# Weaving an SSD's input stage and chunks into the steps of an RWKV recurrence

### Which function is being tuned?

```python
f_a, xb, gb, z, xbc, dt_f, dt_b = jnp.split(h @ w_in[l], IN_SPLITS, axis=-1)
y_a, n_a = rwkv7_mixer(f_a, ...)      # 8 heads of 64, both directions
y_b, n_b = rglru_mixer(xb, gb, ...)
y_c, n_c = ssd_mixer(z, xbc, dt_f, dt_b, ...)
o = jnp.concatenate([y_a, y_b, y_c], axis=-1) @ w_out[l]

def ssd_mixer(z, xbc, dt_f, dt_b, s0, conv_w, conv_b, dt_bias, a_log, d_skip, norm_g):
    xbc = jax.nn.silu(depthwise_conv_centred(xbc, conv_w, conv_b))      # input stage
    xs, bm, cm = jnp.split(xbc, [D_C, D_C + G_C * N_C], axis=-1)
    ...
    for d, dt_raw in enumerate((dt_f, dt_b)):
        dt = jax.nn.softplus(dt_raw + dt_bias[d])                       # input stage
        yd, s_fin = ssd_chunked(orient(xh), orient(dt), a, orient(bh), orient(chh), s0[:, d])
        y = y + orient(yd)
    yg = y * jax.nn.silu(z)
    ...

def ssd_chunked(x, dt, a, bh, ch, s0):                                  # chunks of 128 tokens
    lmat = jnp.exp(jnp.where(causal, acs[..., :, None] - acs[..., None, :], -jnp.inf))
    cb = jnp.einsum('bclhn,bcshn->bhcls', cc, bc)
    y_diag = jnp.einsum('bhcls,bcshp->bclhp', cb * lmat, xd)
    chunk_states = jnp.einsum('bclhn,bhcl,bclhp->bchpn', bc, decay_states, xd)
    ...                                                                 # scan over chunks
    y_off = jnp.einsum('bclhn,bchpn,bhcl->bclhp', cc, s_prev, jnp.exp(acs))
    return (y_diag + y_off), s_fin
```

### What does the change do?

The SSD's input stage becomes a class of pieces that runs beside the two prompt steps (4 banks per direction). The sample steps are split in two runs of the same code: the first 7 with the RG-LRU and the modulation (3 banks), the last 9 with the SSD chunks (2 banks, since the chunks take four). The chunks' work is cut into 23 pieces per chunk, with single buffers for what depends on one chunk, in place of two; a chunk's output goes to DRAM (`YTOK`) and is loaded again by the outputs. Scan and outputs stay a stage of their own, now ahead of the RWKV output.

```diff
+class SsdInput:
+    PER = 5
+    PIECES = 1 + PER * (SSD_NCH + 1) + 1
...
+    def vector(self, dve):
...
+        for j in range(SSD_NCH + 1):
+            for v in range(self.PER):
...
+                if j < SSD_NCH and v < 4:
...
+                    if v == 0:
+                        dve.wait_ge(self.pads, 4)
+                        dve.wait_ge(self.par_in, 16)
+                        dve.wait_ge(self.u_in[j % 2], 32 * (j // 2 + 1))
+                        if j:
+                            dve.wait_ge(conv.sem, conv.at("xc", j - 1))
+                        conv.done(dve.tensor_scalar(cv[:, lo:lo + W], ub[:, lo - 2:lo - 2 + W], tap(0), tap(4), ALU.mult, ALU.add), "c0")
+                    elif v < 3:
+                        at(f"c{v - 1}")
+                        conv.done(dve.scalar_tensor_tensor(cv[:, lo:lo + W], ub[:, lo - 2 + v:lo - 2 + v + W], tap(v), cv[:, lo:lo + W],
+                                                           ALU.mult, ALU.add), f"c{v}")
...
+                yield
+        yield
...
+class SsdChunks:
+    PER = 23
+    PIECES = 2 + PER * NT + 1
...
+        self.tp, self.gp, self.sp = s.ps("tp", [P, 2, 512]), s.ps("gp"), s.ps("sp")
...
+    def tensor(self, pe):
...
+            for v in range(self.PER):
+                if v == 0:
+                    pe.wait_ge(self.xbc_in[c % 2], 32 * (c // 2 + 1))
+                    if c:
+                        dve_at("yb", c - 1)
+                        act_at("st1", c - 1)
...
+                    for n in range(8):
+                        pe.transpose(self.tp[:, n // 4, n % 4 * P:(n % 4 + 1) * P], self.xbc[:, c % 2, n, :], k.ident[:])
...
+                if v == 15:
+                    dve_at("xd1")
+                    act_at("bt")
+                    outputs(0)
+                if v == 17:
+                    dve_at("m3")
+                    outputs(1)
+                if v == 18:
+                    states(0)
+                if v == 20:
+                    act_at("st0")
+                    states(1)
+                yield
...
+    def vector(self, dve):
...
+                if v in (2, 4, 6, 8):
...
+                    done(dve.tensor_tensor(lm[:, hs, :], bc[:, hs, :], cols[:, hs].unsqueeze(2).broadcast_to([P, SSD_HG, P]),
+                                           ALU.subtract), f"sub{q}")
...
+                if v in (3, 5, 7, 9):
...
+                    done(dve.tensor_scalar(part, part, 0.0, None, ALU.min), f"clamp{q}")
+                if v in (10, 12, 14, 15):
...
+                    done(dve.tensor_tensor(part, part, self.g[:, q // 2, q % 2].unsqueeze(1).broadcast_to([P, SSD_HG, P]), ALU.mult), f"m{q}")
...
+SPLIT = 7
...
-def rwkv_recurrence(nc, d):
+def recurrences(nc, d):
...
-        def run(tag, chunk0, n_chunks, beside=()):
-            last_step = n_chunks - 1
+        def run(tag, chunk0, total, first_step, n_chunks, BANKS, beside):
             with ExitStack() as inner:
                 q = Scope(nc, inner, tag)
-                BANKS = 3 if beside else 4
...
-        run("rc", 0, TC // RC)
+        run("rc", 0, TC // RC, 0, TC // RC, 4, (SsdInput,))
...
-        run("rs", TC // RC, TS // RC, (Lru, Modulation))
+        first, steps = SPLIT, TS // RC
+        run("rs", TC // RC, steps, 0, first, 3, (Lru, Modulation))
+        keep = SsdState(nc, stack)
+        run("ry", TC // RC, steps, first, steps - first, 2, (lambda *where: SsdChunks(*where, keep),))
+        ssd_outputs(nc, d, keep)
...
-STAGES = (modulation, projection, rwkv_recurrence, rwkv_output, ssd, output_projection, moe, final_norm)
+STAGES = (modulation, projection, recurrences, rwkv_output, output_projection, moe, final_norm)
```

### What does the profiler show before the change?

How to read it: one execution, slowest core, us unless ns; L and a number is a source line. 1 busy time by engine, 2 the same in 40 slices (tenths; PEclk the granted TensorE clock), 3 DMA queues, 4 the chain that set the end, 5 groups by cost and what they waited for, 6 DMA issues and landing times. The chain is left out here.

```text
span 5080.8 us, 88921 instructions
## 1 busy us (share of the span) xinstructions
PE 4230.9 (83%) x38904; PEld 3348.1 (66%) x38904; DVE 2514.2 (49%) x3021; ACT 1675.1 (33%) x2028; POOL 506.4 (10%) x411
## 2 busy tenths in 40 slices
PE   4599999999879999911756999749999999999980
PEld 1599999999867777701643444447777777777760
DVE  2400154544324444436553332356666666666657
ACT  0211133333234444403232000005555555555540
POOL 0300011111101111110100000000001001010004
PEclk7699999999989999955568999859999999999995
DMA  8522233333335555325306322246888888888866
GB/s 324 191 65 65 74 117 105 116 109 116 92 106 154 159 155 158 112 108 167 83 28 234 108 83 74 93 167 238 301 294 304 292 293 295 292 298 303 294 220 256
DMA packets 604870, 894.46 MB, mean 176 GB/s; under 512 B 154739, under 2 KB 376207, under 8 KB 577983
## 3 DMA queue, kind: packets, MB, share of 16 engines
q1 hardware_dynamic: 562316, 794.86, 46.3%
q10 hardware_dynamic: 32964, 56.31, 3.3%
q0 software_dynamic: 9216, 37.75, 3.0%
HBM read 745.23 MB, written 143.58 MB: 175 GB/s over the span
## 5 line engine op out<-in xcount | busy, mean ns | idle before, releaser
L2756 DVE TENSOR_TENSOR ex_lo<-moe_raw,ex_hi 128x2048 fp32r<-128x2048 f32 x384 | 880.2, 2292 | 415.3 <-ACT ex_hi L2692 415.2
L2692 ACT ACTIVATE ex_hi<-moe_raw 128x2048 fp32r<-128x2048 f32 x384 | 735.4, 1915 | 575.5 <-PE ex_bank L2634 354.9
L794 PE MATMUL feat_acc<-proj_hH,feat_wH 128*128 128x384 f32 x2112 | 719.0, 340 | 18.4 <-DVE feat_wL L763 10.4
L794 PE MATMUL feat_acc<-proj_hH,feat_wL 128*128 128x384 f32 x2112 | 709.6, 336 | 0.0
L794 PE MATMUL feat_acc<-proj_hL,feat_wH 128*128 128x384 f32 x2112 | 709.4, 336 | 0.0
L2231 PE MATMUL op_acc<-op_w,op_yT 128*128 128x512 f32 x1152 | 497.4, 595 | 25.0 <-DMA op_w<-in_w_out 25.0
L2231 PEld LDWEIGHTS op_acc<-op_w,op_yT 128*128 128x128 f32 x1152 | 220.5, 192 | 301.3 <-issue 301.3
L794 PEld LDWEIGHTS feat_acc<-proj_hH,feat_wH 128*128 128x128 f32 x2112 | 398.6, 189 | 24.5 <-DVE feat_wL L763 10.8
L794 PEld LDWEIGHTS feat_acc<-proj_hL,feat_wH 128*128 128x128 f32 x2112 | 398.7, 189 | 0.0
L794 PEld LDWEIGHTS feat_acc<-proj_hH,feat_wL 128*128 128x128 f32 x2112 | 398.4, 189 | 0.0
L763 DVE TENSOR_TENSOR feat_wL<-proj_raw,feat_wH 128x1024 fp32r<-128x1024 f32 (+1 forms) x88 | 106.7, 1214 | 579.2 <-ACT feat_wH L731 579.0
(11 more groups left out here) (414 smaller groups left out, 6401.8 us busy)
## 6 DMA issues: line engine op xcount, KB each, us to landing
moe_raw<-in_w_gate SPq DMA_DIRECT2D x256, 512.0 KB, 6.7
moe_raw<-in_w_up SPq DMA_DIRECT2D x256, 512.0 KB, 9.0
moe_raw<-in_w_down SPq DMA_DIRECT2D x256, 512.0 KB, 6.6
md_slab<-in_w_mod SPq DMA_DIRECT2D x64, 1024.0 KB, 5.0
proj_raw<-in_w_in SPq DMA_DIRECT2D x86, 512.0 KB, 3.8
mod_slab<-in_w_mod SPq DMA_DIRECT2D x8, 4096.0 KB, 30.8
scratch_FEAT<-feat_out ACTq DMA_DIRECT2D x43, 576.0 KB
rr_feat<-scratch_RW SPq DMA_DIRECT2D x144, 128.0 KB, 3.2
```

The source lines that it names most:

```text
L794: last = pe.matmul(acc[n % 2][:, g, 0:SEG], a[:, part, t, :], b[:, k, cols], start=k == 0 and j == 0, stop=k == KT - 1 and j == 2)
L2692: act.activation(hi[:, n % NS], raw[:, n % NRAW], ACT.Copy).then_inc(hi_made, 1)
L2756: dve.tensor_tensor(lo[:, n % NS], raw[:, n % NRAW], hi[:, n % NS], ALU.subtract).then_inc(lo_made, 1)
```

### How fast was the old version?

| | |
|---|---|
| time, median of 3 | 5072.58 us |
| the profiled execution's own time | 5083.04 us |
| its span | 5080.8 us |
| TensorE busy | 4230.9 us (83%) |
| VectorE busy | 2514.2 us (49%) |
| ScalarE busy | 1675.1 us (33%) |
| GpSimd busy | 506.4 us (10%) |
| granted TensorE clock, whole span | 0.898 of full speed |
| prompt steps, first load issued | 1385.00 us |
| sample steps, first load issued | 1464.25 us |
| RWKV output, first load issued | 2168.06 us |
| SSD input stage, first load issued | 2276.93 us |
| SSD chunks, first load issued | 2370.69 us |
| last output of the last chunk | 2598.85 us |
| SSD outputs, first load issued | 2637.20 us |

### Did it help?

The edit saved 2.3% of the run time.

The changed kernel takes 4962.72 us (median of 4 runs, 4955.61 to 4968.62) against 5079.52 us for the kernel before, run beside it: ratio 0.9765, 95% interval 0.9742 to 0.9789. The profiled execution's span fell from 5080.8 to 4966.9 us, by 113.9 us.

The account below looks back on a forecast made before the run. The prediction took TensorE to bound the recurrences, with the SSD input stage on VectorE and its chunks passing between both. Its terms, -322 + 50 + 25 + 90 + 60 = -97 us, gave 4975 us, range 4900 to 5050.

Parts of the forecast that it names:

- What leaves the end, 322 us: End of the program: SSD input stage and chunks, first load to last output, leave; nothing else runs there, so -322 us.
- Prompt, +50: Prompt steps: convolution (about 62 us) and decays (some 8) go between VectorE's evictions; about 110 us instead of about 60.
- Start of the third run, +25: Sample steps: a third run of the recurrence starts empty and needs about 25 us to reach pace, as the second did.
- Chunks in the last nine steps, +90: Last nine sample steps: TensorE's chunk work, about 156 us, takes about 90 at full clock, added to full TensorE; VectorE's fits.
- RG-LRU and modulation in seven steps instead of sixteen, +60: First seven sample steps: same work in less than half the steps, waits behind 2.4 us scans, denser slab loads; +60 us.
- The rival: Last nine steps: two banks stop TensorE running ahead, chunks add 231 us, not 90; about 5160 us; slower given 0.06.

### Why was the prediction right in its sum, and where two of its terms were not?

The main cause is shown: 322 us in which only the SSD's input stage and chunks ran left the end of the program, and most of that, but not all, came back in the steps that took the work in: 42 us in the prompt, 179 us in the sample steps. With 13 us of smaller differences (-8.3 and -6.1 between the stages, +4.0 in the outputs, +1.3 at the start, -3.9 at the end) the span fell by 113.9 us, from 5080.8 to 4966.9; the time fell from 5079.52 to 4962.72 us, ratio 0.9765 (0.9742 to 0.9789). Predicted were 4975 us, with a range from 4900 to 5050.

The prediction was a sum of five terms: -322 for what leaves the end, +50 in the prompt, +25 for the start of a third run, +90 for the chunks in the last nine steps, +60 for the RG-LRU and the modulation in less than half the steps. Three held, two were wrong in opposite ways.

- **What leaves the end, 322 us.** As measured: these stages ran alone, so all of it was on the path.
- **Prompt, +50.** Measured +42.2 us (from 85.2, counted from its first load at 1379.09 us, to 127.3), for the reason given: VectorE went from 18.4 to 42.4 us in the stretch of 50 us, and TensorE from 47.5 to 32.1. The estimate put 62 us for the convolution and 8 for the decays between VectorE's evictions; while the stage ran alone VectorE was busy 60.8 us with both, so the estimate was some 9 us too high. What was not foreseen is that the stage itself became shorter. Run by itself ahead of the prompt it takes 77.1 us where it took 93.8, as its convolution starts 6.9 us after its first load instead of 27.4, no longer behind the decays. The time was then 4990.34 us: weaving the stage is worth 28 us by the times (33 in the traces) and its new form about 17.
- **Start of the third run, +25.** Measured 27.6 us (74.4 us between the state updates around it, less a step of 46.8). With the chunks taken out of the steps again that start cost 16.6 us (46.4 less 29.8); the other 11 us came with the chunks: TensorE waited 8.1 us for the load of the SSD's initial state and transposed it for 3.0 us, in the path of the recurrence.
- **Chunks in the last nine steps, +90.** Measured 9 x 17.0 = 153 us. This term was too small by 63 us. A step without a chunk takes 29.8 us with the same two banks, a step with one 46.8. TensorE's groups of a chunk take 12.65 us (55.5 + 15.5 + 13.7 + 8.7 + 5.7 + 2.1 us in eight steps, by eight), 114 us in all against the 90 estimated. About 1.15 of the 12.65 is the clock: 24 output products took 2.89 us at a clock of 1.00, which makes 46.2 us of the 55.5; at the full clock that the estimate assumed, the work is 11.5 us per chunk, 104 in all. The rest is what the term left out. Per step TensorE is 43.2 us busy, 1.6 more than a bare step's 28.9 and the chunk's 12.65, at a mean granted clock of 0.93 instead of 1.00. And it is idle 3.6 us instead of 0.85: of 28.9 idle us in eight steps 12.0 were waits for VectorE's evictions and 15.0 gaps in its own issue. 12.65 + 1.6 + 2.75 is 17.0. Over nine steps that is 104 us of work, some 25 for the lower clock (the 1.6 counted in, which no run separates) and 25 of idle time.
- **RG-LRU and modulation in seven steps instead of sixteen, +60.** Measured -3 us: with a bare step at 29.6 us they cost 222 us over sixteen steps and 219 over seven. In the last six of the seven steps, 345 us, VectorE was 177 us busy, the DMA share 0.63 and TensorE 303 us busy. Its idle time there, 42 us, is no more than the 49 us in the last fifteen of the sixteen steps before: the work only stood closer together. The step of the prediction that failed is that density itself costs.

The two errors, +63 and -63 us, have nothing to do with each other, and that they cancel is luck: the total was better than its parts. The prompt, 8 us cheaper than estimated, and the 13 us of smaller differences, which no term foresaw, are why the time fell by more than forecast.

The rival, that with two banks per direction TensorE couldn't run ahead of VectorE and each chunk would add its whole 25.7 us, with a time near 5160 us, fell: a chunk added 17.0 us, not 25.7. With the chunks taken out of the steps again, bare steps with 2, 3 and 4 banks took 29.8, 29.6 and 29.9 us. Work added to the woven steps cost 0.7 to 0.9 us per us on TensorE (output products made twice: 5009.96 us) and 0.4 to 0.45 on VectorE (clamps made four times: 4988.73 us). So TensorE does set most of these steps, but not alone: VectorE, 20.9 of 24 us busy in the first half of a step, holds back part of them. Whether more banks would shorten the woven steps, and how much of the 2.75 us of added idle time is due to the second buffers that the chunks gave up, was not tried.

A chunk became cheaper for TensorE by moving, too. By themselves the nine chunks kept it 155 us busy before, and 161 in the new form, both at a mean granted clock of 0.58; woven in, they take 114 us. The Trainium skill ("TensorE: Matmul & The Clock Gate", What's actually happening) says that the gate lets through either half of the pulses or all of them, 1.2 or 2.4 GHz. By that rule a mean of 0.58 is a stretch mostly at the lower level; the rows agree, with 0.50 while the input stage ran alone (2277 to 2370 us of the kernel before) and 1.00 in the bare steps.

### What carries over to other kernels?

Before weaving a stage into a loop, measure the bare step of the loop and the stage's work on the loop's fullest engine, at the clock that the loop has. Here a bare step of 29.8 us and 11.5 us of TensorE per chunk at full clock account for 41.3 of the 46.8 us that a step with a chunk then took; the other 5.5 us were added idle time and a lower clock, and only the woven kernel showed them. The chunks by themselves showed 17.2 us of TensorE each, at a clock of 0.58; that this comes near the 17.0 us that a chunk added is no rule. What weaving saves is the stage's time alone less its cost in the loop: the chunks' 228 us, already overlapped with each other, became 181 with the start of their run, the input stage's 77 us became 43. A rewrite inside a stage can bring half as much again (17 us here beside 33). Spreading the same woven work over sixteen steps instead of seven had brought nothing: TensorE was 92% busy in the sixteen and 88% in the seven, and VectorE and the DMA queues were not full in the seven (51% and a share of 0.63).

### What did the runs show of the hardware that was not expected?

In seven of the last eight steps TensorE's clock fell to its lower level during or right behind a short idle time, for some 3 to 11 us. Five times that was a gap of 1.7 to 3.0 us in its own issue, with no wait that the profile shows, and twice a wait of 2.7 us for VectorE. One step of the changed kernel: TensorE's timeline (start, us, instruction, idle before it), then its granted clock ahead of the gap, after it and later.

```profile
2129.56 0.33 PE L1892 MATMUL ry_bank<-ry_vT,ry_Bt 64*64 64x64 f32 x4 [2.11 <-issue]
...
2132.27 5.38 PE L1381 MATMUL chunk_tp<-chunk_xd,chunk_lm 128*128 128x64 f32 x24
...
2140.97 2.89 PE L1381 MATMUL chunk_tp<-chunk_xd,chunk_lm 128*128 128x64 f32 x24
```

```profile
2127.00:2129.50 2.50, 0.45 (x16) 0.31 (x12) 1.63 (x3) 0.00 (x0) 0.00 (x0) 1.00 0.49 144
...
2131.00:2141.00 10.00, 10.00 (x115) 9.70 (x111) 3.12 (x5) 1.15 (x3) 0.00 (x0) 0.52 0.01 2
2141.00:2152.00 11.00, 11.00 (x202) 9.18 (x202) 1.78 (x4) 2.85 (x8) 0.00 (x0) 1.00 0.18 56
```

The same 24 output products take 5.38 us at 0.52 and 2.89 us at 1.00. In a later step, the one of the eight without a fall, a gap of 2.45 us left the clock at 1.00, though a gap of 1.68 us had been followed by a fall. What makes the gaps, and why the clock falls after one and not after another, the traces do not show.
